# Causal mask of the stick-breaking heads: from a TensorE matmul to a VectorE addition

**Trace summary.** How to read it: one execution, slowest core, us unless ns; L and a number is a source line. 1 busy time by engine, 2 the same in 40 slices (tenths; PEclk the granted TensorE clock), 3 DMA queues, 4 the chain that set the end, 5 groups by cost and what they waited for, 6 DMA issues and landing times. The chain is left out here.

```text
span 452.9 us, 7910 instructions; the slowest of 8 cores (447.1 to 452.9 us)
## 1 busy us (share of the span) xinstructions
PE 428.9 (95%) x3194; PEld 391.7 (86%) x3194; DVE 297.4 (66%) x441; ACT 219.7 (49%) x393; POOL 48.0 (11%) x63
## 2 busy tenths in 40 slices
PE   4899999989999999998999899997998999999997
PEld 4898899989998998987889798976688999999995
DVE  2993377684575766666444279547527988888885
ACT  3955544353164346375254137143318576656661
POOL 1035020000201221011001511410000000000000
PEclk9798999999999999999999999996989999999999
DMA  7864253510423293006201812575774889999701
GB/s 194 301 215 141 94 181 104 186 48 1 76 114 139 58 255 107 1 23 213 60 36 51 230 46 75 186 211 231 239 280 171 262 276 331 339 314 335 292 0 47
DMA packets 21045, 73.19 MB, mean 162 GB/s; under 512 B 3165, under 2 KB 3169, under 8 KB 21010
## 3 DMA queue, kind: packets, MB, share of 16 engines
q1 hardware_dynamic: 16018, 55.71, 37.9%
q0 software_dynamic: 4992, 16.99, 11.6%
HBM read 63.60 MB, written 9.09 MB: 161 GB/s over the span
## 5 line engine op out<-in xcount | busy, mean ns | idle before, releaser
L1202 PE MATMUL ps<-sb_w_hi,sb_h_hi 128*128 128x256 f32 (+3 forms) x288 | 84.2, 292 | 7.8 <-DVE sb_w_lo L859 6.2
L1203 PE MATMUL ps<-sb_w_lo,sb_h_hi 128*128 128x256 f32 (+3 forms) x288 | 82.7, 287 | 0.0
L1204 PE MATMUL ps<-sb_w_hi,sb_h_lo 128*128 128x256 f32 (+3 forms) x288 | 82.5, 286 | 0.0
L1692 PEld LDWEIGHTS ps<-sb_h,sb_late 128*128 128x128 f32 x512 | 61.6, 191 | 3.0 <-issue 0.9
L1202 PE MATMUL ps<-sb_h_hi,sb_w_hi 128*128 128x348 f32 (+1 forms) x192 | 62.5, 326 | 1.4 <-issue 1.4
L1692 PE MATMUL ps<-sb_h,sb_late 128*128 128x129 f32 x512 | 62.3, 274 | 0.8 <-ACT sb_h L1595 0.8
L1202 PEld LDWEIGHTS ps<-sb_w_hi,sb_h_hi 128*128 128x128 f32 (+1 forms) x288 | 53.0, 184 | 11.1 <-issue 6.5
L1203 PE MATMUL ps<-sb_h_lo,sb_w_hi 128*128 128x348 f32 (+1 forms) x192 | 61.9, 322 | 0.7 <-issue 0.7
L1204 PE MATMUL ps<-sb_h_hi,sb_w_lo 128*128 128x348 f32 (+1 forms) x192 | 61.8, 322 | 0.0
L1203 PEld LDWEIGHTS ps<-sb_w_lo,sb_h_hi 128*128 128x128 f32 (+1 forms) x288 | 53.1, 184 | 0.6
L1204 PEld LDWEIGHTS ps<-sb_w_hi,sb_h_lo 128*128 128x128 f32 (+1 forms) x288 | 53.0, 184 | 0.6
(11 more groups left out here) (265 smaller groups left out, 742.8 us busy)
## 6 DMA issues: line engine op xcount, KB each, us to landing
sb_late<-w_late SPq DMA_DIRECT2D x64, 512.0 KB, 6.6
sb_raw<-w_first SPq DMA_DIRECT2D x22, 512.0 KB
k_out<-sb_k POOLq DMA_DIRECT2D x8, 520.5 KB
v_out<-sb_v POOLq DMA_DIRECT2D x4, 1024.0 KB, 4.8
sb_raw<-w_late SPq DMA_DIRECT2D x8, 512.0 KB
sb_raw<-x_all SPq DMA_DIRECT2D x4, 521.0 KB
sb_v<-x_all SPq DMA_DIRECT2D x4, 521.0 KB, 14.0
sb_cache<-w_v SPq DMA_DIRECT2D x2, 528.0 KB, 10.1
```

Source lines behind the costliest of these rows:

```text
L1202: pe.matmul(out, hi[0], hi[1], start=start, stop=False, skip_group_check=True)
L1203: pe.matmul(out, hi[0], lo[1], start=False, stop=False, skip_group_check=True)
L1204: return pe.matmul(out, lo[0], hi[1], start=False, stop=stop, skip_group_check=True)
L1692: last = pe.matmul(up_bank(j), tile("up", j)[:, k * P:(k + 1) * P], h2[:, k, :], start=(k == 0), stop=(k == KT - 1))
```

**Old kernel.**

- Time, median of 3 runs: 457.65 us (457.35 to 465.1)
- Profiled execution: 455.07 us
- Its span, slowest core (core 3): 452.9 us
- Spans of the eight cores: 447.1 to 452.9 us
- Busy: PE / DVE / ACT: 428.9 / 297.4 / 219.7 us
- PE busy in 102 to 128 us: 26.00 of 26.00 us
- PE busy in 128 to 160 us: 31.04 of 32.00 us
- PE busy in 160 to 215 us: 53.51 of 55.00 us
- DVE busy in the same three stretches: 12.63, 22.81, 36.75 us
- Granted TensorE clock in them: 1.00

**Computes.**

```python
z = jnp.einsum('bqhd,bkhd->bhqk', q, k).astype(jnp.float32) / math.sqrt(HEAD_DIM)
mask = (kpos[None, :] < qpos[:, None]) & kvalid[None, :]
log_keep = jnp.where(mask, jax.nn.log_sigmoid(-z), 0.0)
after = lax.cumsum(log_keep, axis=3, reverse=True) - log_keep
a = jnp.where(mask, jnp.exp(jax.nn.log_sigmoid(z) + after), 0.0)
return jnp.einsum('bhqk,bkhd->bqhd', a.astype(v.dtype), v)
```

**Patch.** For the stick-breaking heads, VectorE adds the mask to the scores while it moves them from PSUM to the SBUF buffer `w`. The exponential, the maximum and the subtraction read `w`; the running sum is written over its own input `a`. The mask matmuls and the bf16 identity are gone. The next head's scores wait for the mask addition, and a load into the buffer `a` waits for the subtraction instead of the running sum.

```diff
@@ -319,7 +319,7 @@
         cache=m.buf("cache", CACHE, D // 2), o_part=m.buf("o_part", NQ),
         o_root=m.buf("o_root", NQ), q_spread=m.buf("q_spread", D // 2),
         blockones=m.buf("blockones", P), ntri=m.buf("ntri", P), later=m.buf("later", P), negones=m.buf("negones", 1),
-        identb=m.buf("identb", P, dtype=BF16), gate_tok=m.buf("gate_tok", NBLK, H_FOX),
+        gate_tok=m.buf("gate_tok", NBLK, H_FOX),
         rcol=m.buf("rcol", NBLK), rown=m.buf("rown", NQ), own_sq=m.buf("own_sq", NQ), q_sq=m.buf("q_sq", 2, NQ),
         qk_gain=m.buf("qk_gain", 2), bias=m.buf("bias", 1), lf_new=m.buf("lf_new", 1), own_col=m.buf("own_col", 1),
         page=m.buf("page", PAGES, dtype=I32), page_f=m.buf("page_f", PAGES), part_i=m.buf("part_i", 2, dtype=I32), page_id=m.buf("page_id", 1, dtype=I32),
@@ -332,7 +332,7 @@
     b |= dict(o_sq=b["q"][:, 0:SB_PAIRS, :], on=b["q"][:, 0:SB_PAIRS, :])
     names = ("ones built filled copied x_sq x_hi x_lo summed gate_tok gate_proj h_own own_sq own_sum col_sums sums "
              "rstd rcol rown gate_biased gate_exp gate_cap gate_log gate decay_sum "
-             "decay_hi decay_lo w_hi w_lo job act_empty dve_empty z e_done capped l_done softplus scanned x_done p_done "
+             "decay_hi decay_lo w_hi w_lo job act_empty dve_empty z e_done capped l_done softplus scanned masked x_done p_done "
              "mx nmx p_raw rden turn turn_act turn_dve pv o_moved q_sq q_norm q_done k_sq k_norm k_done ks_hi ks_lo "
              "qs_hi qs_lo own_in front_v front_moved decay_zero ramp masks o_sq2 o_part o_root on "
              "rows cache_prod after dec_k dec_exp dec_cap dec_log "
@@ -435,7 +435,6 @@
             dve.memset(b["blockones"][HD:P, HD:P], 1.0)
             dve.wait_ge(s["built"], 4)
             dve.tensor_copy(b["part"][:, :], b["part_i"][:, 0:1]).then_inc(s["copied"], 1)
-            dve.tensor_copy(b["identb"][:, :], b["ident"][:, :])
             dve.tensor_copy(b["sel"][0:H_FOX, :], b["ident"][0:H_FOX, 0:H_FOX])
             for tile in range(TILES):
                 rows, at = slice(tile * TILE, (tile + 1) * TILE), tile * (TILE + H_FOX)
@@ -498,7 +497,7 @@
             elif earlier:
                 pool.wait_ge(s["dec_k"], half * PAGES + UNITS[earlier[-1]][2] + 1)
             elif slot >= CACHE:
-                pool.wait_ge(s["scanned"], NH // 2)
+                pool.wait_ge(s["x_done"], NH // 2)
             pool.indirect_dma_start(
                 cache_slot(b, slot), None, d["cache_k" if which == "k" else "cache_v"],
                 bass.IndirectOffsetOnAxis(ap=b["rows"][:, half, page:page + 1], axis=0)).then_inc(
@@ -741,11 +740,11 @@
             mine = [job for job in FILL[n] if job[0] in BY_ACT]
             first = 0 if fox or not h else 5 if n == 7 else 2
             if not fox:
-                act.wait_ge(s["z"], n + 1)
+                act.wait_ge(s["masked"], n + 1)
 
                 if n == 0:
                     act.wait_ge(s["decay_lo"], 1)
-                act.activation(thirds(b["a"]), ps[:, 0:3, 0:THIRD], ACT.Exp).then_inc(s["e_done"], 1)
+                act.activation(b["a"][:, 0:TZ], b["w"][:, 0:TZ], ACT.Exp).then_inc(s["e_done"], 1)
                 act.wait_ge(s["capped"], n + 1)
                 act.activation(b["a"][:, 0:TZ], b["a"][:, 0:TZ], ACT.Ln, bias=one[:, :]).then_inc(s["l_done"], 1)
                 for job in mine[:min(first, 1)]:
@@ -1067,23 +1066,25 @@
             z, sp_, w = ps[:, 0:3, 0:THIRD], b["a"][:, 0:TZ], b["w"][:, 0:TZ]
             first = 0
             if not fox:
+                dve.wait_ge(s["z"], n + 1)
+                if n:
+                    dve.wait_ge(s["turn"], 3 * n)
+                dve.tensor_tensor(thirds(w), z, thirds(b["mask_sb"]), ALU.add).then_inc(s["masked"], 1)
                 dve.wait_ge(s["e_done"], n + 1)
                 dve.tensor_scalar(sp_, sp_, BIG, None, ALU.min).then_inc(s["capped"], 1)
                 if mine and mine[0][0] == "q":
                     empty(mine[0])
                     first = 1
                 dve.wait_ge(s["l_done"], n + 1)
-                dve.tensor_tensor(thirds(sp_), thirds(sp_), z, ALU.max).then_inc(s["softplus"], 1)
-                if n:
-                    dve.wait_ge(s["turn"], 3 * n)
+                dve.tensor_tensor(sp_, sp_, w, ALU.max).then_inc(s["softplus"], 1)
                 dve.wait_ge(s["softplus"], n + 1)
 
-                dve.tensor_tensor_scan(w, sp_, sp_, 0.0, ALU.add, ALU.max).then_inc(s["scanned"], 1)
+                dve.tensor_tensor_scan(sp_, sp_, sp_, 0.0, ALU.add, ALU.max).then_inc(s["scanned"], 1)
                 if mine and mine[first][0] in ("q", "K"):
                     empty(mine[first])
                     first += 1
                 dve.wait_ge(s["scanned"], n + 1)
-                dve.tensor_tensor(thirds(w), z, thirds(w), ALU.subtract).then_inc(s["x_done"], 1)
+                dve.tensor_tensor(w, w, sp_, ALU.subtract).then_inc(s["x_done"], 1)
             else:
                 largest(n)
                 if n in (8, 10, 12):
@@ -1341,9 +1342,7 @@
             if n > NH // 2:
                 pe.wait_ge(s["mx"], n - NH // 2)
             elif n:
-                pe.wait_ge(s["p_done"], n)
-            else:
-                pe.wait_ge(s["masks"], 2)
+                pe.wait_ge(s["masked"], n)
             pe.wait_ge(s["ks_lo"], n + 1)
             pe.wait_ge(s["qs_lo"], 2 * n + 2)
             if fox:
@@ -1352,10 +1351,9 @@
                 z, t0, t1 = ps[:, c, 0:THIRD], c * THIRD, (c + 1) * THIRD
 
                 for part in range(2):
-                    pe.matmul(z, b["qs"][:, n % 2, part, :], b["ks"][:, n % 2, t0:t1], start=(part == 0), stop=False)
-                if not fox:
-                    last = pe.matmul(z, b["identb"][:, :], b["mask_sb"][:, t0:t1], start=False, stop=True)
-                else:
+                    last = pe.matmul(z, b["qs"][:, n % 2, part, :], b["ks"][:, n % 2, t0:t1], start=(part == 0),
+                                     stop=(part == 1 and not fox))
+                if fox:
                     g = n - NH // 2
                     last = pe.matmul(z, b["sel"][:, g:g + 1].broadcast_to([P, P]), b["decay"][:, t0:t1],
                                      start=False, stop=True)
```

**Outcome.** Run time went up by 0.59%.

The changed kernel takes 458.62 us (median of 17 executions); the kernel before, timed beside it, takes 457.07 us (17 executions). The ratio is 1.0059 with a 95% interval of 1.0031 to 1.0088. The change made the kernel slower by 2.7 us, between 1.4 and 4.0 us. The ratio counts only the fast executions of each kernel, so it is not the ratio of the two medians, and the profiled execution of the changed kernel (465.38 us) is not among them.

What follows compares the result with a forecast made beforehand. TensorE was taken to bound the stick-breaking heads, with odd heads' chains ending last in places. 5.2 us of passes against 3.8 us saved gave about 1.4 us longer, rounded down to 1.1: 458.8 us, range 455.0 to 461.8 us.

Steps and rivals of the forecast that it cites:

- the passes: Eight mask passes added to VectorE, 1.23 us each; the heads not hiding them were to lengthen by 5.2 us together.
- The saved matmuls: 24 at 0.16 us, 3.8 us in all: Mask matmuls ending each third of the stick-breaking scores leave TensorE, claimed to save 3.8 us.
- its extreme: Case in which the saved matmuls merely become waits on TensorE: a loss of up to 5 us.
- Heads 2, 4 and 6 hide the pass: VectorE is free about 139.6 us, the exponential waits for ScalarE until 141.72 us, so the pass costs nothing there.
- Heads 1, 3 and 7 pay 1.3 us each, head 5 half of that: Heads 1, 3, 7 have a TensorE wait at chain's end, pay 3.9 us; heads 0 and 5 pay half, 1.3 us together.
- Head 0 pays half, 0.65 us: First stick-breaking head: half the 1.3 us of pass and hand-over, by estimate; heads 0 and 5 together 1.3 us.

**Why the prediction was right about the time, and wrong in two of its terms.**

**The outcome.** The prediction was 458.8 us, 1.1 us over the kernel before, within 2%. The time was 458.62 us, but 2.7 us over the kernel before timed beside it. The direction holds; the growth was forecast at less than half of its size. That the time came out within 0.2 us is luck: the median that the forecast started from (457.65 us) was 0.6 us above the one timed beside the change, and the slowest core grew by less than the eight heads did (4.2 us and more). Of the forecast's terms, the passes were priced at 5.2 us and cost 6.8 us, and the removal was priced at 3.8 us and brought 2.5 us.

**The main cause.** The mask pass on VectorE (1.24 us) lies on the chain of steps of a head, and that chain holds up the emptying of TensorE's filler jobs. From the first score matmul to the exponential of head 8, the first FoX head (the stage, in what follows), the kernel took 147.75 us before and 151.94 us after, on cores that kept their clock. With the mask matmuls removed and no pass it took 145.2 us; with the passes and the matmuls both, 154.5 us. So the passes cost 6.8 us and the removal gives 2.5 us, which together is the 4.2 us lost. TensorE's idle time in 62 to 216 us rose from 4.3 to 11.2 us on the same core.

**The saved matmuls: 24 at 0.16 us, 3.8 us in all.** The count and the price of one were right, the worth was too high: 2.5 us. With the matmuls removed alone, the first exponentials of heads 0 to 8 came earlier by 0.48, 0.47, 0.94, 1.42, 1.42, 1.89, 2.17, 2.49 and 2.44 us on core 1. The 0.48 us per head do not arrive at heads 1, 4 and 8. What head 0 saved is gone 9.4 us into the stage, where the filler matmuls start when they did before; what holds them there is open. Before heads 4 and 8 TensorE waits for VectorE's copy of the turned weights, 2.4 us in all with the matmuls and without them, and a new wait of 0.4 us for ScalarE appears ahead of head 4: the matmuls saved there became waiting. The prediction had that case only as its extreme (nothing of the saving kept, a loss of up to 5 us) and left it out of its sum.

**Heads 2, 4 and 6 hide the pass.** Right for heads 2 and 4, nearly so for head 6. With the pass in these three heads alone the stage was 146.9 us, 0.85 us shorter than before. Head 2 came 0.50 us sooner, as much as with its matmuls removed and no pass (0.47 us). In head 6 ScalarE waited 0.32 us for the pass. The forecast had VectorE free about 139.6 us in head 4; it was free at 140.1 us, after one more step for the query norm. Head 4 had room for that, head 6 not quite.

**Heads 1, 3 and 7 pay 1.3 us each, head 5 half of that.** Right in sum (forecast 4.6 us), though not in its shares. In the changed kernel each odd head's exponential came 0.6 to 0.7 us later than the head ahead of it explains, head 5 like the rest. That is after the 0.48 us saved in its own scores; the gross price, an estimate from the two, is thus some 1.1 to 1.2 us in all four.

**Head 0 pays half, 0.65 us.** This is the step that failed. With head 0 alone put back to the old way, the stage fell from 151.94 to 149.55 us: head 0 cost 2.4 us net of its saved matmuls, and its exponential was 2.65 us late. The pass was priced by its own length, as in the other heads, without asking what stood ahead of it in VectorE's order. There it queued behind the splitting of head 1's keys (1.24 us), which before had run beside ScalarE's exponential. With the pass moved ahead of that split the stage was 150.8 us, so the place alone was worth 1.1 us; the other 1.3 us, about the length of the pass, stayed.

**What the sum lacked: the clock.** TensorE's 2.4 us wait in head 0 was new. Behind it the granted clock fell on some cores and not on others. Core 3 and then core 1 after the change, in windows around that wait (the window, its length, then busy time and count of PE, PEld, DVE, ACT and POOL, then the granted clock as a share of 2.4 GHz, the DMA share and GB/s):

```profile
66.00:72.00 6.00, 6.00 (x40) 6.00 (x39) 3.57 (x4) 2.25 (x2) 0.00 (x0) 1.00 0.60 174
72.00:76.00 4.00, 1.61 (x9) 1.31 (x8) 3.99 (x4) 0.06 (x1) 0.00 (x0) 0.94 0.00 0
76.00:79.50 3.50, 3.50 (x16) 3.50 (x15) 1.84 (x3) 2.91 (x3) 0.00 (x0) 0.58 0.00 0
79.50:84.00 4.50, 4.50 (x39) 4.29 (x38) 2.29 (x7) 0.38 (x1) 0.54 (x1) 1.00 0.41 128
```

```profile
72.00:76.00 4.00, 1.94 (x13) 1.65 (x11) 3.72 (x3) 0.21 (x1) 0.00 (x0) 1.00 0.05 18
76.00:79.50 3.50, 3.18 (x20) 3.18 (x21) 1.85 (x3) 2.05 (x3) 0.00 (x0) 1.00 0.00 0
```

On core 3 the clock was at its lower level, 1.2 GHz instead of 2.4, for most of 76.0 to 79.5 us, while TensorE worked without a break. Core 1 reached the same wait 1.5 us later (idle until 76.3 us, core 3 until 74.8 us) and kept its clock. The fall cost 1.3 us: the stage was 153.2 us on core 3 and 151.94 us on core 1. Four of eight cores fell in this execution; with head 0's wait removed (head 0 put back) or halved (its pass moved ahead of the key split) none fell in head 0. The Trainium skill says in "TensorE: Matmul & The Clock Gate", section "What's actually happening", that a monitor sets the clock by how busy TensorE has been of late. The trace agrees: TensorE was busy for 1.61 of 4.00 us just before the low stretch. Why core 1, idle for the same time, kept its clock, no run here shows.

**What stays open.** The stage grew by 4.2 us, or 5.5 us with the low clock, and the kernel's time by 2.7 us (1.4 to 4.0). From head 8's exponential to the end the profiled executions took 235.5 to 239.0 us before and 235.2 to 238.8 us after on seven cores, so nothing there shows the stage's loss being given back. But the mean of the eight cores' spans follows the stage. Taken over the executions that the ratios count, on the chip of four of the experiments, it moved from 450.1 us by +1.7 us with head 0 put back, +2.7 us with head 0's pass moved ahead of the key split, -1.0 us with the pass in heads 2, 4 and 6 alone and -2.4 us with the removal alone, where the stage moved by +1.8, +3.0, -0.9 and -2.5 us. For the change that mean is 454.6 us, against 449.3 us in the profiled execution of the kernel before. So the stage's loss reaches the end of the cores. The metric is the slowest of eight cores, which differ by several microseconds in the later part and in their start; why the slowest grew by less than the mean is open.

**What to carry to other kernels.**

Work moved off the busiest engine is worth what the chain around it lets through: here TensorE was over 97% busy, yet the 3.8 us taken off it brought 2.5 us, and the work put on an engine that was idle a third of the time cost 6.8 us, because the steps of a head and the emptying of TensorE's banks share that engine's order. Before moving an operation, look up for each place what stands ahead of it in the new engine's order and which engine was running beside it; the first head was unlike the others. A pass is free where its consumer waits for something else: here only in heads 2 and 4, and nearly in head 6, where ScalarE had to move an output first.

**What the runs showed of the hardware.**

- An idle stretch of 2.4 us on TensorE was followed, on four of eight cores, by about 3 us at 1.2 GHz; with the wait cut to 1.2 us no core of eight fell there. With both the mask matmuls and the passes the wait was 2.1 us, and three of eight fell. A shorter one can do it too: in the kernel before, core 6 alone fell to 1.2 GHz (granted 0.50 in 212 to 215 us) behind an idle stretch of 1.5 us that all eight cores had.
- A two-operand fp32 pass over 128x1044 on VectorE took 1.24 us with one operand in PSUM and 1.24 to 1.25 us with both in SBUF; a bf16 mask as the second operand changed nothing (1.24 us). The running sum took 2.33 us in place as well as out of place.
- The stage of eight heads repeated within 0.03 us over the eight cores of the kernel before, while the whole spans differed by 5.8 us. A stage between two fixed instructions separated kernels whose times could not be told apart.
